# Keeping expert results as DRAM rows instead of scattering them by one-hot products

**Profiler page.** The page is one execution under the profiler, slowest core; times in us unless marked ns, Lnnn a source line. Parts: engine busy times, 40 slices in busy tenths (PEclk is TensorE's granted clock), DMA queues, the critical chain, the costliest instruction groups (busy, mean ns, idle before and its releaser), DMA issues.

```text
span 1137.1 us, 15439 instructions
## 1 busy us (share of the span) xinstructions
PE 1080.7 (95%) x6273; PEld 698.2 (61%) x6273; DVE 451.0 (40%) x977; ACT 267.4 (24%) x441; POOL 108.8 (10%) x139
## 2 busy tenths in 40 slices
PE   4799999999999899999999899999989799999997
PEld 2686698886378654444444578748878644444444
DVE  0343774965730522111112585865432521111123
ACT  2212111334230411111111345233330411111112
POOL 5012122120000100000002001211000100000000
PEclk9899899999999999999999999999988899999999
DMA  9798656347969499969999622000159599999991
GB/s 350 260 387 309 234 210 250 121 148 290 396 275 371 164 390 419 420 248 421 420 420 352 241 74 74 1 1 3 34 227 421 201 377 420 421 419 420 422 416 58
DMA packets 86451, 315.11 MB, mean 277 GB/s; under 512 B 11205, under 2 KB 12581, under 8 KB 61812
## 3 DMA queue, kind: packets, MB, share of 16 engines
q1 hardware_dynamic: 83144, 309.49, 69.3%
q0 software_dynamic: 2448, 3.48, 0.9%
q10 hardware_dynamic: 796, 1.23, 0.3%
HBM read 316.47 MB, written 3.15 MB: 281 GB/s over the span
## 4 chain that ended last, share of the span: by engine, by line
PE 89%; DVE 3%; SPq 3%; ACT 1%; DMA 1%; issue 1%; ACTq 1%; DVEq 0%
PE bank L1221 21%; PE bank L823 17%; PE bank L1254 10%; PE bank L893 8%; PE bank L1146 6%; PE bank L834 5%; PE bank L856 2%; PE bank L1229 2%; PE bank L964 1%; PE bank L1518 1%; SPq L524 1%; PE bank L1067 1%; PE bank L1508 1%; PE bank L1426 1%; PE bank L1136 1%
## 5 line engine op out<-in xcount | busy, mean ns | idle before, releaser
L823 PE MATMUL bank<-arena,ring 128*128 128x256 f32 x960 | 212.4, 383 | 5.3 <-ACT arena L1691 2.7
L823 PEld LDWEIGHTS bank<-arena,ring 128*128 128x128 f32 x960 | 183.0, 192 | 31.5 <-issue 4.2
L1221 PE MATMUL bank<-ring,arena 128*64 128x512 f32 x704 | 153.7, 593 | 0.2 <-issue 0.2
L1221 PEld LDWEIGHTS bank<-ring,arena 128*64 128x64 f32 x704 | 51.3, 137 | 98.7 <-issue 98.7
L2446 DVE TENSOR_TENSOR arena<-arena,bank 128x512 f32<-128x512 f32 x17 | 18.1, 1067 | 222.1 <-PE bank L1221 222.1
L893 PE MATMUL bank<-arena,ring 128*128 128x256 f32 x384 | 86.6, 388 | 2.8 <-issue 2.8
L1221 PE MATMUL bank<-arena 128*64 128x512 f32 x384 | 84.1, 592 | 0.0
L1146 PE MATMUL bank<-arena 128*128 128x256 f32 x336 | 82.1, 390 | 1.9 <-DVE arena L2464 1.9
L893 PEld LDWEIGHTS bank<-arena,ring 128*128 128x128 f32 x384 | 74.6, 195 | 13.7 <-issue 3.4
L1146 PEld LDWEIGHTS bank<-arena 128*128 128x128 f32 x336 | 62.1, 194 | 10.8 <-issue 3.7
L1254 PE MATMUL bank<-ring,arena 128*64 128x512 f32 x288 | 63.8, 595 | 0.0
(11 more groups left out here) (387 smaller groups left out, 1333.8 us busy)
## 6 DMA issues: line engine op xcount, KB each, us to landing
ring<-in_moe_w SPq DMA_DIRECT2D x112, 1024.0 KB, 15.9
arena<-in_moe_w SPq DMA_DIRECT2D x80, 1024.0 KB, 17.0
ring<-in_mod_w SPq DMA_DIRECT2D x24, 2048.0 KB, 12.8
ring<-in_ev_w_in SPq DMA_DIRECT2D x13, 2048.0 KB, 12.8
ring<-in_od_w_rkv SPq DMA_DIRECT2D x6, 2048.0 KB, 14.5
ring<-in_ev_w_out SPq DMA_DIRECT2D x4, 2048.0 KB, 20.7
ring<-in_od_w_o SPq DMA_DIRECT2D x2, 2048.0 KB, 10.3
token_rows<-arena SPq DMA_DIRECT2D x2, 1024.0 KB
```

The source lines that it names most:

```text
L823: mm = pe.matmul(ps[:, c * S:(c + 1) * S], w_cols(slot)[:, k, (2 * half + c) * P:(2 * half + c + 1) * P], src[:, k, :], start=(k == 0), st ...
L1221: mm = pe.matmul(bank[4 + half][e * C:(e + 1) * C, :], hgT[:, kb, e * C:(e + 1) * C], piece(slots[e], kb), start=(kb == 0), stop=(kb == KB ...
```

**Starting point.**

- median of 3 executions: 1141.19 us (1133.58 to 1141.98)
- span of the profiled execution: 1137.1 us
- PE busy: 1080.7 us, 95%
- DVE, ACT, POOL busy: 451.0, 267.4, 108.8 us
- chain that ended last: PE 89%, of it L1221 21%, L1254 10%, L1146 6%
- L2446 (once in every block): x17
- bytes moved: 315.11 MB, mean 277 GB/s

**Computes.**

```python
def grouped_moe(h, router_w, router_b, w1, w3, w2):
    logits = jnp.einsum('bsd,de->bse', h, router_w).astype(jnp.float32) + router_b.astype(jnp.float32)
    probs = jax.nn.softmax(logits, axis=-1)
    ...                                   # best of 4 groups by its two best experts
    top_w, top_i = lax.top_k(masked, TOP_K)
    top_w = top_w / jnp.sum(top_w, axis=-1, keepdims=True)
    gates = jnp.sum(jax.nn.one_hot(top_i, N_EXPERTS) * top_w[..., None], axis=-2)
    hidden = jax.nn.silu(jnp.einsum('bsd,edf->bsef', h, w1)) * jnp.einsum('bsd,edf->bsef', h, w3)
    hidden = hidden * gates.astype(hidden.dtype)[..., None]
    return jnp.einsum('bsef,efd->bsd', hidden, w2).astype(h.dtype)
# w1, w3: (2, 16, 1024, 512); w2: (2, 16, 512, 1024); all float32
```

**Modification.** The result rows of a block, `ymoe`, are stored by an indirect transfer into `y_dram`, a DRAM tensor with one row for each token and choice. In the loop this is done for all blocks but the last. After the loop the rows are read back once, VectorE multiplies them by the gates and adds the two choices, and TensorE turns the sum into the four PSUM banks, on top of which the last block alone is scattered by a one-hot product. Which token stands in which place comes from a table in DRAM: four indirect transfers write an entry (token and choice, gate) for each token, and one transfer reads the table back. `y_dram` is zeroed and the table is filled ahead of that. The ring has 11 places; a unit is now half of w1, w3 or w2 for both experts and takes one place.

```diff
-POOL_SLOTS = 10
-TAKES = [[(2, 3), (4, 5), (6, 7), (8, 9), (0, 1)], [(4, 5), (0, 1), (6, 7), (8, 9), (2, 3)]]
-DOUBLES = 3 * NE // 2
+POOL_SLOTS = 11
+ORDER = [[6, 7, 8, 5, 10, 0, 1, 2, 3, 4, 9], [4, 5, 0, 1, 10, 6, 7, 8, 2, 3, 9]]
+MIX_UNIT = 37
+UNITS = 3 * NE
...
 # SyncE
+                    for rows in y_dram:
+                        sp.dma_start(rows.rearrange("(p r) (c s) -> p (r c) s", r=4, s=S),
+                                     zeros.unsqueeze(1).to_broadcast([P, 16, S])).then_inc(base["zeroed"], 16)
...
+                for u in range(POOL_SLOTS, UNITS):
+                    wait_unit(l, u - POOL_SLOTS)
+                    for e in range(2):
+                        half_load(u, e)
...
 # GpSimd
             def fetch_rows(l):
                 m = M[l]
-                pool.wait_ge(stored, 16 * (l + 2))
+                pool.wait_ge(tabled, 16 * LAYERS)
+                pool.wait_ge(m["indexed"], l + 1)
+                for tt in range(NT):
+                    for r in range(2):
+                        pool.indirect_dma_start(table_dram[l], bass.IndirectOffsetOnAxis(ap=slot_of[:, tt, r:r + 1], axis=0),
+                                                entry[:, tt, r, :], None, bounds_check=P * MAXB - 1,
+                                                oob_is_err=False).then_inc(tabled, 16)
+                pool.wait_ge(tabled, 16 * (LAYERS + 4 * (l + 1)))
+                pool.dma_start(table[:, 0:2 * MAXB], table_dram[l].rearrange("(p g) c -> p (g c)", p=P)
+                               ).then_inc(table_landed, 16)
+                pool.wait_ge(stored, 16 * (l + 1))
...
                 pool.wait_ge(m["spread_ready"], 2)
                 fetch()
-                with pool.Fori(1, total) as g:
-                    pool.wait_ge(m["spread_ready"], g + 2)
+                with pool.Fori(0, total - 1) as g:
+                    pool.wait_ge(m["spread_ready"], g + 3)
                     pool.sem_inc(pool_chain, 1)
                     fetch()
+                    pool.wait_ge(m["y0_ready"], g + 2)
+                    pool.wait_ge(m["y1_ready"], g + 2)
+                    pool.sem_inc(pool_chain, 1)
+                    pool.indirect_dma_start(y_dram[l], bass.IndirectOffsetOnAxis(ap=moved[:, 1:2], axis=0), ymoe, None,
+                                            bounds_check=2 * S - 1, oob_is_err=False).then_inc(m["y_kept"], 16)
+                    pool.wait_ge(m["y_kept"], g * 16 + 16)
+                    pool.sem_inc(m["y_free"], 1)
...
+                pool.wait_ge(m["w1_done"], blocks_then * 2 + 1)
+                pool.sem_inc(pool_chain, 1)
+                pool.dma_start(yrows.rearrange("p r t d -> p (r t) d"),
+                               y_dram[l].rearrange("(q p) d -> p q d", p=P)).then_inc(m["gathered"], 16)
...
 # TensorE, in a block after the w1 and w3 products
-                    pe.wait_ge(m["y1_ready"], g + 1)
                     pe.wait_ge(m["fetched"], g * 16 + 16)
...
-                    scatter(0)
+                    rows_in(range(6))
                     pe.wait_ge(m["hid_ready"], g + 1)
                     for f in range(FB):
-                        mm = pe.transpose(bank[4][:, f * P:(f + 1) * P], hid[:, f * P:(f + 1) * P], ident[:])
+                        mm = pe.transpose(bank[3][:, f * P:(f + 1) * P], hid[:, f * P:(f + 1) * P], ident[:])
                     mm.then_inc(m["hidT_full"], 1)
-                    pe.wait_ge(m["hgb_ready"], g + 2)
-                    pe.wait_ge(m["pick_ready"], g + 3)
-                    slot_rows(bank[7][:, 0:1], pick)
-                    scatter(1)
+                    rows_in(range(6, KB))
                     pe.wait_ge(m["hidT_ready"], g + 1)
...
 # TensorE, after the blocks
-                scatter(0, last=True)
-                scatter(1, last=True)
+                for tt in range(NT):
+                    pe.wait_ge(m["mixed_rows"], NT * l + tt + 1)
+                    mixed_rows(tt)
+                for half in range(2):
+                    pe.wait_ge(m["y1_ready" if half else "y0_ready"], total + 1)
+                    scatter(half)
...
 # VectorE, ahead of the blocks
+                dve.wait_ge(table_landed, 16 * (l + 1))
+                kept = table[:].rearrange("p (g c) -> p g c", c=2)[:, :, 0]
+                link(ts_(rows_of[:], kept, S - 0.5, -float(S), ALU.is_ge, ALU.mult))
+                link(tt_(rows_of[:], rows_of[:], kept, ALU.add))
+                dve.tensor_copy(moved[:, 0:1], rows_of[:, 1:2]).then_inc(m["spread_ready"], 2)
...
 # VectorE, in a block
-                    pick_step(lambda ins: after(ins, 0)).then_inc(m["pick_ready"], 1)
...
-                    tt_(spread, spread, spread2, ALU.add).then_inc(m["spread_ready"], 1)
+                    dve.wait_ge(m["y_free"], g + 1)
+                    if last:
+                        dve.wait_ge(m["gathered"], 16 * (l + 1))
+                        for tt in range(NT):
+                            ins = ts_(yrows[:, 0, tt, :], yrows[:, 0, tt, :], entry[:, tt, 0, 1:2], None, ALU.mult)
+                        link(ins)
+                        for tt in range(NT):
+                            stt(yrows[:, 0, tt, :], yrows[:, 1, tt, :], entry[:, tt, 1, 1:2], yrows[:, 0, tt, :], ALU.mult,
+                                ALU.add).then_inc(m["mixed_rows"], 1)
+                    else:
+                        dve.tensor_copy(moved[:], moves[:, bass.ds(g, 1), :].rearrange("p a c -> p (a c)")
+                                        ).then_inc(m["spread_ready"], 1)
```

More of the change, by code:

```diff
@@ L111, in trunk @@
     plan = []
-    doubles = []
+    units = []
     n_dma = {"la": 3, "lb": 3}
@@ L121, in trunk @@
         use = []
[L122 to L127, removed]
+        for u in range(UNITS):
+            slot = ORDER[len(units)][u % POOL_SLOTS]
+            landed[slot] += 2
+            use.append((slot, landed[slot]))
+        units.append(use)
     places = {(s, kind): [n for n, row in enumerate(rows) if row[0][0] == kind]
@@ L180, in trunk @@
         level = sb("level", [P, 7, P])
-        iota = sb("iota", [P, P])
-        pcol0 = sb("pcol0", [P, 1])
+        level_flat = level[:].rearrange("p i s -> p (i s)")
+        iota = level_flat[:, 0:S]
+        spread = level_flat[:, S:2 * S]
+        pick2 = level_flat[:, 2 * S:3 * S].rearrange("p (t c) -> p t c", t=NT)
         tok_id = sb("tok_id", [P, NT])
-        slot_row = sb("slot_row", [P, 1], mybir.dt.uint32)
-        rows_dram = nc.dram_tensor("token_rows", (S + 1, D), F32, kind="Internal").ap()
+        moved = sb("moved", [P, 2], mybir.dt.uint32)
+        moves = sb("moves", [P, MAXB, 2], mybir.dt.uint32)
+        table = sb("table", [P, 2 * (MAXB + 2)])
+        here = sb("here", [P, 2])
+        rows_of = sb("rows_of", [P, MAXB + 2])
+        slot_of = sb("slot_of", [P, NT, 2], mybir.dt.uint32)
+        entry = sb("entry", [P, NT, 2, 2])
+        rows_dram = nc.dram_tensor("token_rows", (S, D), F32, kind="Internal").ap()
+        y_dram = [nc.dram_tensor(f"expert_rows{l}", (2 * S, D), F32, kind="Internal").ap() for l in range(LAYERS)]
+        table_dram = [nc.dram_tensor(f"slot_table{l}", (P * MAXB, 2), F32, kind="Internal").ap() for l in range(LAYERS)]
         tie4 = sb("tie4", [P, 4])
@@ L236, in weight, with weight_half, piece @@
             return arena[:, 7 * BUF + (slot - SLOTS) * TILE:7 * BUF + (slot - SLOTS + 1) * TILE]
[L238 to L245, removed]
+        def weight_half(slot, e):
+            if slot == 9:
+                return buf(5 if e else 1)
+            if slot == 10:
+                return buf(3 + e)
+            return weight(slot)[:, e * BUF:(e + 1) * BUF]
+        def piece(slot, e, kb):
+            return weight_half(slot, e)[:, (kb % 4) * W:(kb % 4 + 1) * W]
         w_cols = lambda slot: weight(slot).rearrange("p (k n) -> p k n", k=KB)
@@ L350, in trunk @@
         shared = {n: sem(f"moe_{n}") for n in ("const_full", "logit_full", "lmax", "route_act", "sel_ready", "rank_full", "tab_ready",
[L351 to L354, removed]
+                                               "slots_ready", "indexed", "scat_done", "mixed_rows", "gathered", "zeroed", "pick_ready", "hN_full", "hN_evac")}
+        tabled = sem("tabled")
+        table_landed = sem("table_landed")
+        moe_names = ["gath_full", "hga_ready", "hgb_ready", "w1_done", "w3_done", "silu_done", "hid_ready",
+                     "hidT_full", "hidT_ready", "down_half", "y0_ready", "y1_ready", "spread_ready", "fetched",
+                     "y_free", "y_kept"]
         M = [dict(shared, **{n: sem(f"m{l}_{n}") for n in moe_names}) for l in range(LAYERS)]
@@ L557, in wait_used, with wait_unit, last_unit @@
                     sp.wait_ge(proj_full, (FULL_LORA if at >= 2 else FULL_RANKS) + 2 * at + 2)
+            def wait_unit(l, u, held={}):
+                pair, kind, h = u // 6, u % 6 // 2, u % 2
+                if held.get("of") != (l, pair):
+                    held["of"] = (l, pair)
```

(134 more changed lines are left out.)

157 lines of the change are left out of this document (63 added, 94 removed).

**Forecast.** The prediction took TensorE to set layer 0's pace and weight transfers to limit layer 1. Its terms, 25 - 5 - 1.5 + 7 - 1.5, sum to 24 us saved: 1117 us, range 1099 to 1137.

**Outcome.** New time over old: 0.9897, so faster.

| | before | after |
|---|---|---|
| median of 20 executions | 1141.24 us (1133.58 to 1146.29) | 1127.89 us (1119.03 to 1138.52) |
| span of the profiled execution | 1137.1 us | 1126.1 us |
| layer 0, end of the output projection to the last scatter | 261.3 us | 244.1 us |
| layer 1, the same stretch | 237.1 us | 243.1 us |
| all the rest of the span | 638.7 us | 638.9 us |

The ratio of the times is 0.9897, with a 95% interval from 0.9872 to 0.9921. By it the kernel is about 12 us faster, half of the 24 us that were forecast (the medians lie 13.4 us apart); 1127.89 us lies inside the range. The two stretches are read from the profiled executions, one of each kernel: layer 0 gains 17.2 us and layer 1 loses 6.0 us.

A forecast was written before the change was run, and what follows sets the result against it.

The forecast's parts named there:

- 2.8 us in every block: Both expert stages: middle part falls from 5.3 to 2.5 us, saving 25 us over layer 0's nine blocks, 22 over layer 1's eight.
- 5 us for the chain of table writes, table read and first fetch: Layer 0, before the second block's rows: four indirect writes, table read and fetch cost 5 us, partly hidden by first products.
- 1.5 us for the mixing at its end: End of each layer: transposes of the mixed rows cost 1.5 us per layer.
- The step that failed: Layer 1's expert stage: transfers at about 420 GB/s land the last weights around 1107 to 1110 us, gaining 7 us, not 22.
- The forecast's slower case: Table chain takes 25 us per layer, stores and read back delay weights: layer 0 gains nothing, layer 1 loses 15 us; 1156 us.

**Why the prediction was right about layer 0 and wrong about layer 1.**

The measured outcome has one cause for the gain and one for what is missing. The gain is TensorE's: 2.8 us less in each of layer 0's nine blocks. It is missing in layer 1 because that layer's expert stage, from the first w1 product to the end of the last w2 product, is now bound by its transfers. The change adds 3.9 MB on GpSimd's queue and a pause at the start, which outweigh the 2.1 MB that the eleventh place holds ahead: TensorE was busy 209 of 209 us before and is busy 187 of 215 us now.

- The forecast saved 2.8 us in every block, by leaving 2.5 us between the two groups of products. This held: layer 0's blocks went from 26.11 to 23.32 us, 25 us over nine. With 2.35 us of TensorE time put back into each block of layer 0 alone, everything else of the change left in, that layer took 269.3 us where it took 261.3 before the change, and the kernel took 1155.9 us.
- The forecast charged layer 0 with 5 us for the chain of table writes, table read and first fetch, and with 1.5 us for the mixing at its end. This held in size: TensorE waited 3.6 us for the fetch, and the second products behind that wait took 8.4 us instead of 7.0; the stretch from the last w2 product to the last scatter grew from 4.7 to 6.0 us. In five other profiles with this layer unchanged the wait was 2.8 to 6.7 us.
- Not forecast: 2.3 us more ahead of layer 0's first block. The change also drops the two scatters of zeros that used to clear the result's banks while TensorE waited for the router, and the granted clock then stood at half (below); no run put them back. Layer 0 as a whole gained 17.2 us, and 14 to 16 us in those five profiles, where 18.5 were forecast.
- The step that failed is layer 1's: it was to gain 7 us, less 1.5 at the end, with the last weights landing at 1107 to 1110 us on the clock of the trace before, which is 197 to 200 us after the first w1 product. They landed after 211.4 us, the last w2 products ended after 215.1 where 209.1 were needed before, and layer 1 lost 6.0 us. The term was worked out as bytes at the full rate from the first product on: 83.3 MB at 420 GB/s, 198 us. Measured were 84.3 MB, which is 201 us. To these come 3.6 us of slow start (189 and 370 GB/s in the first two slices), 3.3 us of pause, and 3.9 us at the end, where the rate falls to 241 and 12 GB/s in the last two slices. So the bytes were right to 1 MB, and what was put at nothing is the time in which the transfers do not run at their full rate; the trace before had a slow start (283 and 320) and a slow end (119) too. The table chain was charged to layer 0 alone.
- What the change's additions cost layer 1, by taking one piece away there at a time: with stores that move no rows the stage was 3.6 us shorter, with a read back of 16 KB instead of 2 MB 5.2 us, with a first fetch that doesn't wait for the table 3.6 us. With all three gone it took 201.8 us and the kernel 1112.4 us, and TensorE still waited 12 us for weights. So even without these three the stage gains no more than 209.1 - 201.8 = 7.3 us of the 22 us that TensorE saves, and the three cost it 13.3.
- The table chain costs layer 1 through the transfers more than through TensorE. TensorE waits 7.2 us for the first fetch, so the second products come later, and SyncE's queue waits 13.5 us for their places. From 913 to 924 us the rate falls from 420 to 381 and 204 GB/s, in two slices of 5.4 us, which is 3.3 us of transfer time; taking the wait away gave 3.6 us back. GpSimd's stores and read back count against SyncE's weights in the same way. The Trainium skill, "DMA: Bandwidth & Descriptors", section "Issuing engines are not separate DMA queues", says that transfers run on the same 16 engines and interleave, whichever engine issued them. The trace agrees: two queues together stay at 420 GB/s, and 1.78 and 2.08 MB fewer on GpSimd's queue shortened the stage by 3.6 and 5.2 us.
- The forecast's slower case, 1156 us, had a table chain of 25 us in each layer as its condition. From the first table write to the landing of the first fetch the chain did take 22.5 us in layer 0 and 25.2 us in layer 1, but 14 us of first products ran beside it, and TensorE waited 3.6 and 7.2 us. The other half of that case, stores and read back that hold up the weights, is what happened in layer 1.
- That 1127.89 us lies inside the forecast's range of 1099 to 1137 us owes to the width of that range: layer 1 went the other way than forecast.

Left open: with 9 us of TensorE work added to layer 1 alone, the stage grew by only 3.0 us, but the kernel by 8 us, to 1135.7 us; the profiled execution lost the rest ahead of layer 1, where its code is the same. What the eleventh place alone is worth was not tried. The lengths of the stage are from one profiled execution of each kernel; the medians of the kernels with one piece taken away, 1126.9 to 1128.2 us, do not resolve the single steps, and that with all three gone does.

**What to carry to other kernels.**

When work is taken off the engine that sets the pace, write down for each stage what bounds it next, with the bytes that the change itself adds and the moment from which transfers can run; here layer 1's transfers ended some 6 us before its work, and with the change's own additions taken away the stage gained 7.3 us where TensorE saved 22. Moving results through DRAM is not free merely because another queue carries them: here it traded 22 us of TensorE time for 3.9 MB in a stage that was already streaming at 420 GB/s. In layer 0, where TensorE waited for no weights, the same trade paid 14 to 17 us.

**What the runs showed of the hardware.**

In layer 0, products that only filled a wait went with a higher clock behind it. Before the change, scatters of zeros (L1146) ran while TensorE waited for the router, and the gather of the first block (L1136) took 3.84 us:

```profile
385.36 5.28 PE L1146 MATMUL bank<-arena 128*128 128x256 f32 x16
...
397.24 3.84 PE L1136 MATMUL bank<-arena 128*128 128x128 f32 x32 [0.23 <-DVE arena L2408]
```

After it TensorE idled for 7.0 us in the same place, and the same gather took 5.79 us:

```profile
392.13 0.64 PE L1195 MATMUL bank<-arena,strict 128*128 128x32 f32 x2 [7.04 <-DVE arena L2373]
...
397.77 5.79 PE L1173 MATMUL bank<-scratch,arena 128*128 128x128 f32 x32 [0.69 <-ACT arena L1850]
```

The windows after the change show the granted clock (third number from the end) at half:

```profile
386.00:392.00 6.00, 0.00 (x0) 0.00 (x0) 5.30 (x14) 4.26 (x9) 3.50 (x3) 0.50 1.02 423
392.00:398.00 6.00, 5.19 (x23) 4.79 (x24) 4.81 (x26) 2.39 (x4) 0.00 (x0) 0.50 1.01 419
```

Before the change the first of these windows stood at 0.79, with TensorE busy for 4.64 of its 6 us. The levels 0.50 and 1.00 are the two that the Trainium skill, "TensorE: Matmul & The Clock Gate", section "Part 1: The HAM clock gate", names as 1.2 and 2.4 GHz. The whole stretch from the output projection to the first w1 product grew from 21.3 to 23.6 us, and it took 22.5 to 23.7 us in the profiles of the six other kernels without these scatters. This is read from the traces alone, as no run put the scatters back, and layer 1 does not repeat it: there the clock stood at 0.50 before the change too (901 to 905 us), and the same stretch took 23.3 us before and 22.6 us after.

Dependent transfers of little data took several us each. In layer 1 the chain from the table to the first fetch reads (start us, us):

```profile
892.90 4.08 issue
897.00 5.82 DMA table<-slot_table
...
904.29 8.84 DMA arena<-token_rows,moved
913.17 1.54 PE bank L1242 x6
```

A read of 16 KB took 5.8 us and a fetch of about 55 rows (1.80 MB in eight fetches of 4 KB rows, before the change) 8.8 us; in layer 0 they took 4.1 and 8.2 us. The 2 MB read back landed after 18.8 us in layer 1 and after 9.2 us in layer 0.
